# A decoder block on eight cores: fewer expert gathers on order at the end, and a reordered last stage

### What does this kernel compute?

```python
eid  = ...                 # per token 8 heads x 16 picks out of 16384 experts
gate = softmax(top_s)
act  = gelu(einsum('thkd,td->thk', u_emb[eid], h))
peer = einsum('thk,thkd->td', gate * act, v_emb[eid])
x    = x + gt_f * peer     # gt_f: 1024 gates, from silu(c) @ w_ada + b_ada
out  = rmsnorm(x, norm_final_g)
```

### What does the change do?

The gathers from number 24 on, and the gate's pieces, wait on GpSimd until the gather three before them has landed. VectorE weighs a pick directly behind its own dot. The final gain is multiplied in before the root is known; the scaling by the root is then done half by VectorE and half by ScalarE, into a buffer of its own, and each half is stored by its own queue.

```diff
+LEVEL_AT, LEVEL = N_GATHERS - 8, 3
...
+        gained, out_row = u_prod[:, DQ:2 * DQ], u_prod[:, 2 * DQ:3 * DQ]
...
             sp.wait_ge(out_ready, 1)
-            sp.dma_start(out[:, 0:P], wide_junk[:, 0:P]).then_inc(stored, 16)
+            sp.dma_start(out[:, 0:P], out_row[:, 0:P]).then_inc(stored, 16)
...
                 pool.wait_ge(*used(n - RING))
+                if j >= LEVEL_AT:
+                    gather_landed(pool, j - LEVEL)
                 pool.indirect_dma_start(out=unit(n)[:], out_offset=None, in_=experts,
...
                     pool.wait_ge(*used(TAIL + (k - TAIL_K) // 2 - RING))
+                    gather_landed(pool, N_GATHERS - LEVEL + (k - TAIL_K) // 2)
...
-            e.wait_ge(out_ready, 2)
-            e.dma_start(out[:, P:DQ], wide_junk[:, P:DQ]).then_inc(stored, 16)
+            e.wait_ge(x2_scale, 1)
+            e.activation(out_row[:, P:DQ], gained[:, P:DQ], ACT.Copy, scale=rs[:]).then_inc(out_scaled, 1)
+            e.wait_ge(out_scaled, 1)
+            e.dma_start(out[:, P:DQ], out_row[:, P:DQ]).then_inc(stored, 16)
...
                                        dots[:, j:j + 1]).then_inc(dot_ready, 1)
-                if j:
-                    weigh(j - 1)
-            weigh(N_GATHERS - 1)
+                weigh(j)
...
+            link(e.tensor_tensor(gained, hf[:], gains[:, 1, :], ALU.mult))
             e.wait_ge(x2_root, 1)
-            link(e.reciprocal(rs[:], rs[:]))
-            for i in range(2):
-                half = slice(P * i, P * i + P)
-                e.scalar_tensor_tensor(out=wide_junk[:, half], in0=hf[:, half], scalar=rs[:], in1=gains[:, 1, half],
-                                       op0=ALU.mult, op1=ALU.mult).then_inc(out_ready, 1)
+            e.reciprocal(rs[:], rs[:]).then_inc(x2_scale, 1)
+            e.wait_ge(x2_scale, 1)
+            e.tensor_scalar(out_row[:, 0:P], gained[:, 0:P], rs[:], None, ALU.mult).then_inc(out_ready, 1)
```

More of the change, by code:

```diff
@@ L278, in build @@
         x2_squares, x2_sums, x2_root = sem("x2_squares"), sem("x2_sums"), sem("x2_root")
-        out_ready, stored = sem("out_ready"), sem("stored")
+        x2_scale, out_ready, out_scaled, stored = sem("x2_scale"), sem("out_ready"), sem("out_scaled"), sem("stored")
         def gather_landed(e, j):
```

### Where does the old version spend its time?

The page is one execution under the profiler, slowest core; times in us unless marked ns, Lnnn a source line. Parts: engine busy times, 40 slices in busy tenths (PEclk is TensorE's granted clock), DMA queues, the critical chain, the costliest instruction groups (busy, mean ns, idle before and its releaser), DMA issues.

```text
span 283.8 us, 3592 instructions; the slowest of 8 cores (279.7 to 283.8 us)
## 1 busy us (share of the span) xinstructions
PE 169.4 (60%) x1423; PEld 78.3 (28%) x1423; DVE 137.1 (48%) x354; ACT 38.1 (13%) x93; POOL 39.9 (14%) x47
## 2 busy tenths in 40 slices
PE   1783495996899999983568474343343334334363
PEld 1641163444443464551144131000000000001021
DVE  3142023079962988823020969944544554544422
ACT  2430040000104000141003033100000000000020
POOL 3000000000000000000000377252532533000000
PEclk9999898998999999999659757755555555555555
DMA  5999999999999999999999999999999999999940
GB/s 162 304 328 343 339 340 341 348 348 340 338 348 343 328 325 337 351 333 335 346 341 345 346 342 334 338 322 335 344 341 343 342 349 338 344 340 337 338 144 19
DMA packets 13424, 91.22 MB, mean 321 GB/s; under 512 B 1664, under 2 KB 2064, under 8 KB 2656
## 3 DMA queue, kind: packets, MB, share of 16 engines
q1 hardware_dynamic: 7632, 52.70, 54.4%
q0 software_dynamic: 5344, 36.00, 37.2%
q10 hardware_dynamic: 432, 2.29, 2.5%
HBM read 90.86 MB, written 0.13 MB: 321 GB/s over the span
## 4 chain that ended last, share of the span: by engine, by line
DMA 78%; issue 12%; PE 3%; POOL 3%; DVE 2%; SPq 1%; ACT 0%; DVEq 0%; POOLq 0%
DMA ring<-stream 42%; DMA ring<-experts,eid 22%; DMA ring<-gate_halves 13%; POOL ring L319 2%; SPq L297 1%; PE ps L1047 1%; PE ps L768 1%; PE ps L810 0%; PE ps L989 0%; DVE gate L604 0%; PE ps L828 0%; PE ps L996 0%; POOL ring L327 0%; DVE lhs L706 0%; DVE hf L624 0%
## 5 line engine op out<-in xcount | busy, mean ns | idle before, releaser
L1047 PE MATMUL ps<-ring,lhs 128*32 128x256 f32 x256 | 34.8, 631 | 61.1 <-DVE lhs L706 61.1
L319 POOL DMA_INDIRECT ring<-experts,eid x32 | 34.5, 1077 | 194.9 <-DVE eid L667 156.6
L715 DVE CUSTOM_DVE_ANT_0 shared<-ring,shared 128x1024 f32<-128x1024 f32 x32 | 39.3, 1228 | 45.8 <-DMA ring<-experts,eid 45.6
L820 PE MATMUL ps<-ring,h 128*128 128x512 f32 x128 | 57.9, 609 | 0.0
L820 PEld LDWEIGHTS ps<-ring,h 128*128 128x128 f32 x128 | 24.5, 195 | 29.4 <-issue 29.4
L1047 PEld LDWEIGHTS ps<-ring,lhs 128*32 128x32 f32 x256 | 7.7, 141 | 87.9 <-issue 87.8
L516 DVE CUSTOM_DVE_ANT_0 ring<-ring,c_row 128x1024 f32<-128x1024 f32 x24 | 28.0, 1221 | 1.8 <-DMA ring<-stream 1.7
L432 ACT ACTIVATE gelus<-dots 128x1 f32<-128x1 f32 x32 | 6.5, 203 | 86.8 <-DVE dots L715 86.8
L335 ACT ACTIVATE shared<-ps 128x512 f32<-128x512 f32 (+1 forms) x16 | 7.8, 516 | 60.7 <-PE ps L828 24.9
L757 PE MATMUL ps<-ring,c_col 128*32 128x256 f32 x128 | 9.6, 431 | 9.6 <-DMA ring<-stream 9.6
L810 PE MATMUL ps<-ring,h 128*32 128x128 f32 x256 | 9.5, 293 | 6.3 <-DMA ring<-stream 3.1
(11 more groups left out here) (205 smaller groups left out, 164.3 us busy)
## 6 DMA issues: line engine op xcount, KB each, us to landing
ring<-stream SPq DMA_DIRECT2D x50, 1024.0 KB, 12.6
ring<-gate_whole POOLq DMA_DIRECT2D x3, 512.0 KB, 36.2
h<-xT ACTq DMA_DIRECT2D x1, 1152.0 KB, 8.3
h<-keys_in ACTq DMA_DIRECT2D x1, 1024.0 KB, 12.1
ring<-experts,eid POOLq DMA_INDIRECT x32, 36.5
ring<-gate_halves POOLq DMA_DIRECT2D x2, 256.0 KB, 37.9
kiwi<-kiwi_in POOLq DMA_DIRECT2D x1, 288.0 KB, 10.7
tab<-tables SPq DMA_DIRECT2D x1, 192.0 KB, 9.4
```

The source lines that it names most:

```text
L319: pool.indirect_dma_start(out=unit(n)[:], out_offset=None, in_=experts, in_offset=bass.IndirectOffsetOnAxis(ap=eid[:, j:j + 1], axis=0)).t ...
L715: e.tensor_tensor_reduce(u_prod, unit(n)[:, 0:D], h_spread, 1.0, 0.0, ALU.mult, ALU.add, dots[:, j:j + 1]).then_inc(dot_ready, 1)
L820: last = e.matmul(ps[:, banks[c], :], h[:, k, P * c:P * c + P], block_w, start=(k == 0), stop=(k == KC - 1))
L1047: last = e.matmul(ps[quarter(dq), EXPERTS, 0:DQ], lhs[j % LHS_RING][:], unit(n)[:, first:first + DQ], start=(j == 0), stop=(j == N_GATHERS ...
```

### What were the times without the change?

| | before |
|---|---|
| median of 3 runs | 285.24 us (284.84 to 286.13) |
| profiled execution | 285.69 us, span of its slowest core (core 5) 283.8 us |
| spans of the 8 cores | 279.7 to 283.8 us |
| DMA | 91.22 MB, mean 321 GB/s over the span |
| PE, DVE, ACT, POOL busy | 60%, 48%, 13%, 14% |
| chain that ended last | DMA 78%, issue 12%, PE 3%, POOL 3%, DVE 2% |

### Faster or slower?

Run time stayed within half a per cent, up by 0.32%.

The changed kernel takes 285.95 us (median of 42 runs, 284.22 to 288.88) against 285.11 us (42 runs, 283.91 to 286.84): ratio 1.0032, interval 1.0018 to 1.0047. It is slower by a third of a per cent. The profiled execution took 284.98 us, with a span of 283.0 us on its slowest core (core 3). The profiles are read here for where transfers flow and stop, and the timed runs for how much it costs. The chip has a second, slower state in some of its runs: ratios, intervals and mean spans are from fast runs alone, while the medians beside them take all runs.

A forecast was written before the change was run, and what follows sets the result against it. The prediction took the kernel to be bound by its transfers where the change acts, with a serial tail behind them. 285.2 us less 0.3 (last stage) less 0.3 (levelled engines) gave about 284.6 us, range 282.6 to 286.2 us.

The forecast's parts named there:

- Step 1: Gathers near the end: three on order are some 9 us of work, so leading engines are held at most briefly.
- the strongest way to the slower side: Engines run dry between a landing and its released gather, 0.2 us per last ten pieces: 286.9 us; slower by over 0.5%: 0.16.
- Step 2: Last transfers: a trailing engine moves about 21 GB/s even left alone, so holding the others back gains only 0 to 0.5 us.
- Step 3: Serial tail behind the gate's last piece: changed final scalings let the later store go at 281.45 us, not 281.78: 0.3 us gained.
- Step 4: Behind the last gather: weighing at once spares PE a double backlog, but PE waits for the gate until 276.8 us: no gain.

### Why was the prediction wrong?

The forecast was 284.6 us, a small gain from a shorter last stage and a little from a more even end, with next to nothing lost by the waits. Measured were 285.95 us against 285.11, ratio 1.0032 (1.0018 to 1.0047). The time lay inside the stated range, but the change went the other way.

**Main cause: three on order is too few for the turn-round of a gather, the time from a landing to the first data of the gather that it releases, and what that takes is not all given back.** From 238 to 250 us, when the waits set in, the five profiles with three on order move 309, 324, 317, 315 and 311 GB/s on the mean of the cores; the five without waits or with five on order move 340 to 343. At 12 us that is about 0.9 us of transfers. From 250 to 268 us it is 326 against 335 GB/s on average, another 0.5 us. With the waits taken out of the changed kernel the flow is whole again (341 GB/s) and the ratio 0.9997 (0.9969 to 1.0026). Two on order make the same thing large: 235 GB/s over 238 to 250 us, and a time 2.26% longer (1.0182 to 1.0270). Five on order leave no hole and measured 0.9973 and 0.9997 of the time before; on the chip where both ran, three took 285.56 us and five 285.03. How these 1.4 us of transfers turn into 0.84 us of time is shown less well, as the last paragraph of this section says.

**Step 1, "no engine should starve much", failed.** It counted three gathers as 9 us of work. When a wait is released one of the three has just landed, so two are left, 6.1 us at 342 GB/s. The turn-round has no term in the forecast; with two on order it reads 3.4 us: 0.74 us from the landing to GpSimd's start, 1.30 us on GpSimd, about 1.4 us to the first data. An engine that leads the trailing one by more than 6.1 - 3.4 = 2.7 us runs dry, and the prediction had read a lead of about 4 us from the last stretches of the profile before. The two numbers were never set against each other. With two on order the margin is 3.1 - 3.4, below zero, so even an engine without a lead runs dry; with five it is 12.3 - 3.4 = 8.9 us, and no hole appears. The prediction did name this as the strongest way to the slower side, engines that run dry between a landing and the gather that it releases, and priced it at 0.2 us in each of the last ten pieces, 286.9 us in all. That rival had the mechanism right. Its 2 us are more than the 1.4 us of transfers lost, and it counted nothing given back. The Trainium skill (DMA: Bandwidth & Descriptors, Latency and other measured facts) puts the time to the first byte on GpSimd's path at about 1 us; the trace has more, about 1.4 us behind the end of the instruction.

**Step 2, "the trailing engine is bound by itself", failed.** It was worked out from one stretch of the profile before, 274 to 276 us, with 33 GB/s at a share of 0.10, which gave about 21 GB/s per engine, as when all are busy. The stretch ahead of it speaks against that: 119 GB/s at a share of 0.29 of 16 engines is 25.6 GB/s each. In the later stretch the trace has only twelve packets of 4 KB, most of 0.16 us (26 GB/s), and one of 16 KB on another queue that took 0.95 us and pulls the quotient down. With two on order, and nearly all other engines idle, a gather came 2.44 us behind the one before it. An engine's part of a gather is 64 KB, so the trailing one moved 65.5 KB / 2.44 us = 26.9 GB/s, a quarter more than 342 / 16 = 21.4. So an engine is slower when all are busy, and holding the leading ones back lets the trailing one catch up: at 272 to 274 us the share is 0.86 on the mean of the cores with three on order, where it was 0.33. This is how most of the 1.4 us comes back. The last gather lands on average at 269.4 us in the five profiles with three on order and at 269.1 us in the three without waits, and the gate's last products end 7.2 us behind it instead of 7.6 us. In these single executions the products even end about 0.2 us sooner, so the loss of time shows in the timed runs alone. The Trainium skill (DMA: Bandwidth & Descriptors, Where 436 GB/s comes from) has 16 ports that together carry 435 GB/s, more than the memory gives one core. By that figure an estimate is 27.2 GB/s for each port, and the 26.9 GB/s of the trailing engine agree.

**Step 3, the shorter last stage, was right in kind and less than half in size.** Foreseen were 0.33 us, measured 0.14 us (3.17 to 3.03 us at the low PE clock, 2.97 to 2.82 at the high one). ScalarE's half of the scaling takes 0.40 us, where one VectorE pass takes 0.3 us, and VectorE starts its reciprocal 0.36 us after the root's start instead of 0.29.

**Step 4, weighing a pick at once reaches nothing of the end, held as far as it was tested.** With the new order of weighing alone the mean span over eight cores was 281.44 us against 281.43 (plus or minus 0.27), and the ratio 1.0011 (0.9980 to 1.0043).

**What is settled and what is not.** It is shown that the waits make the hole, and that the depth decides on it. Three against five on order is 0.52 us on one chip, plus or minus 0.44. The size of the loss rests on the 42 runs: two repeats of 12 runs gave 1.0017 and 1.0012 with intervals that reach 1, and the waits alone, with the old order of weighing and the old last stage, measured 1.0002 (0.9983 to 1.0021). With the waits, the new last stage and the old order of weighing it was 1.0000 (0.9965 to 1.0034). The mean spans of that kernel and of the changed one beside it differ by 0.06 us, plus or minus 0.30, so the order of weighing plays a small part at most, but that the waits cost time only beside the new order is not excluded. The metric is the slowest of eight cores. Three on order raised the mean span in all four comparisons on one chip, by 0.10 to 0.31 us, but the changed kernel without its waits raised it by 0.20 us too. The spread of the eight spans was 1.07 to 1.23 us with three on order and 1.11 and 1.15 us in two kernels without waits, against 0.97 to 1.02 us before and 0.91 and 0.76 us with five; this alone shows no effect of the hole on the spread. How much of the 0.84 us is the mean and how much the spread stays open. Open too is why 250 to 268 us runs 3% slower at a share of 0.99; the 8 KB packets of these stretches take 0.398 us on average instead of 0.383.

### What carries over to other kernels?

Before limiting how many transfers are on order, take three numbers from the trace: the turn-round from a landing to the first data of the transfer that it releases (here 3.4 us), the time of one transfer (3.1 us), and how far the leading DMA engine is ahead of the trailing one (about 4 us, an estimate from the end of the profile before). The pieces that remain at a release must last longer than the turn-round and that lead together: here 7.4 us, so at least three remaining, four on order (not tried); five showed no hole. Holding engines level does make the end more even, but it costs at the moment it sets in. And a stretch with few packets is a poor source for the rate of one engine: look at the stretch beside it before resting a step on the quotient.

### What did the runs show of the hardware?

- A trailing DMA engine, with nearly all others idle, moved 26.9 GB/s (64 KB of a gather in 2.44 us), against 21.4 GB/s when all 16 were busy.
- After a gap the first 8 KB packets of an engine took 0.9 to 1.4 us on core 4 of the changed kernel, where half of all packets took 0.31 us or less in the full flow before. A busy share alone does not show this; GB/s beside it does.
- One gather less on order, two for three, took the time from 1.001 to 1.003 of that before to 1.023; what remains on order at a release was then 3.1 us, shorter than the turn-round of 3.4 us.
- The 128x32 weighing pass took 0.53 to 0.54 us instead of 0.30 us in the changed kernel when GpSimd was issuing a gather at the same time, in all 108 such passes of the eight cores from 195 us on, and ended within 0.02 us of GpSimd's instruction. The first two rows below are such a pair on core 3, the third has no gather beside it. It is not GpSimd's activity alone: with the old order of weighing the pass starts about 0.4 us behind GpSimd's instruction and not 0.8, and takes 0.30 us beside it, as in the last two rows (the waits and the new last stage kept, core 3). Why is open.

```profile
254.63 1.30 POOL L325 DMA_INDIRECT ring<-experts,eid  x1 [1.94 <-PE ps L1053]
255.39 0.54 DVE L715 TENSOR_SCALAR lhs<-same_token,gelus,pick_gate 128x32 f32<-128x32 f32 x1 [0.27 <-ACT gelus L439]
...
264.44 0.30 DVE L715 TENSOR_SCALAR lhs<-same_token,gelus,pick_gate 128x32 f32<-128x32 f32 x1 [0.27 <-ACT gelus L439]
```

```profile
241.61 1.30 POOL L325 DMA_INDIRECT ring<-experts,eid  x1 [2.06 <-DMA ring<-experts,eid]
242.03 0.30 DVE L715 TENSOR_SCALAR lhs<-same_token,gelus,pick_gate 128x32 f32<-128x32 f32 x1
```
